# The first two levels of a block inversion on 64x64 diagonal blocks, two stored one above the other

## The edit

The four tiles of a round (d, h) are kept as their two diagonal blocks of 64x64, one above the other, in [128, 4*64] instead of [128, 4*128]. Levels 0 and 1 use matmuls of 64x64 on these, upper and lower half by turns, and VectorE and ScalarE take both d and both heads in one step. The transposes become matmuls against a 64x64 identity. Level 1's Z goes into the full Z by two copies, one per half; the rest of Z is zeroed once at the start, and one corner of it again at the first own rounds. GpSimd expands 16x16 blocks into 64 columns instead of 128.

```diff
@@ storage and masks
-            level_s = a.sb("level", [P, 2, LEVELS, P])
+            level_s = a.sb("level", [P, 2, END, HD])
...
-            Z, X = ([a.sb(f"{m}{s}", [P, 2, 2 * P]) for s in range(SZ)] for m in "ZX")
-            T = [[a.sb(f"T{i}{d}", [P, 2 * P]) for d in D2] for i in R2]
+            Z = [a.sb(f"Z{s}", [P, 2, 2, P]) for s in range(SZ)]
+            ZB, X = ([a.sb(f"{m}{s}", [P, 4 * HD]) for s in range(SZ)] for m in ("ZB", "X"))
+            T = [a.sb(f"T{i}", [P, 4 * HD]) for i in R2]
...
-            INV = [[a.ps(f"INV{i}{d}") for d in D2] for i in R2]
+            INV = [[a.ps(f"INV{m}{i}") for m in "TX"] for i in R2]
+            T_ps, X_ps = ([INV[i][m][:, 0:4 * HD] for i in R2] for m in range(2))
+            corner_ps, Z_ps = ([INV[i][m][:, 4 * HD:8 * HD] for i in R2] for m in range(2))
@@ gpsimd
                             if r >= SZ:
-                                pool.wait_ge(pe_scan.sem, pe_scan.value(r - SZ, "u_1"))
...
+                                pool.wait_ge(pe_level.sem, pe_level.whole((r - SZ) // 2 + 1))
+                            pool_turn.done(pool.tensor_tensor(
+                                ZB[r % SZ][:, :].rearrange("p (c b i) -> p c b i", c=4, i=BLOCK),
...
+                            if first_own(r):
...
+                                pool.memset(Z[r % SZ][half(0), 1, :, half(1)], 0.0).then_inc(z_zeroed, 1)
...
+                    for tile in Z:
+                        pool.memset(tile[:], 0.0).then_inc(z_zeroed, 1)
@@ scalar, level
+                                if n < END - 1:
+                                    act_level.done(act.activation(ZB[r % SZ][:, :], Z_ps[i], ACT.Copy), m, f"Z{n}_{i}")
+                                else:
...
+                                    for h in range(2):
+                                        q = half(h)
+                                        act_level.done(act.activation(Z[r % SZ][q, :, :, q], by_head(Z_ps[i])[q], ACT.Copy),
+                                                       m, f"Z{n}_{i}{h}")
@@ vector, level
+                            if part == "T" and n < END:
...
+                                mask = (level_s[:, :, n, :] if own(r) else level_s[:, 0:1, n, :].broadcast_to([P, 2, HD]))\
+                                    .unsqueeze(2).broadcast_to([P, 2, 2, HD])
+                                dve_level.done(dve.tensor_tensor(by_head(T[i][:, :]), by_head(T_ps[i]), mask, ALU.mult),
+                                               m, f"T{n}_{i}")
+                            if part == "X":
+                                xs = X[r % SZ][:, :]
+                                dve_level.done(dve.tensor_tensor(xs, X_ps[i], xs, ALU.add), m, f"X{n}_{i}")
+                            if part == "T" and n == END:
+                                q, cols = (slice(0, P), slice(0, 2 * HD)) if own(r) else (second, slice(0, 4 * HD))
+                                dve_level.done(dve.tensor_copy(T[i][q, cols], T_ps[i][q, cols]), m, f"T{n}_{i}")
...
@@ tensor, turn
-                                    mm = pe.transpose(FR[0][:, head(2 * d + h)], Z[r % SZ][:, d, head(h)], id_s[:, :])
+                                    for q in (half(0), half(1)):
+                                        mm = pe.matmul(FR[0][q, quad(d, h)], ZB[r % SZ][q, quad(d, h)], id_s[q, q], start=True, stop=True)
@@ tensor, level
+                        tiles = [(d, h, q) for d in D2 for h in range(2) for q in (half(0), half(1))]
...
-                                            mm = pe.matmul(bank[:, head(h)], ab(r, d, h), xs(h), start=True, stop=True)
+                                    for d, h, q in tiles:
+                                        mm = pe.matmul(T_ps[i][q, quad(d, h)], ab(r, d, h)[q, q], xs[q, quad(d, h)],
+                                                       start=True, stop=True)
...
-                                        mm = pe.matmul(bank[:, head(2 + h)], zs(h), tile[:, head(h)], start=True, stop=True)
+                                for d, h, q in tiles:
+                                    mm = pe.matmul(X_ps[i][q, quad(d, h)], zb[q, quad(d, h)], t[q, quad(d, h)],
+                                                   start=True, stop=True)
...
-                                        mm = pe.transpose(bank[:, head(h)], xs(h), id_s[:, :])
+                                for d, h, q in tiles:
+                                    mm = pe.matmul(Z_ps[i][q, quad(d, h)], xs[q, quad(d, h)], id_s[q, q], start=True, stop=True)
```

More of the change, by code:

```diff
@@ L1176, in __init__ @@
         self.causal = a.sb("causal", [P, 2, 2, P])
-        self.same, self.eye = a.sb("same", [P, P]), a.sb("eye", [SOLVED, BLOCK * BLOCK])
+        self.same, self.eye = a.sb("same", [P, HD]), a.sb("eye", [SOLVED, BLOCK * BLOCK])
         self.slots = a.sb("abk", [P, FIRST_SLOTS * 16 * P])
@@ L1274, in x @@
         return scaled.pre[q, pair_of(r, d), "abk".index(name), cols]
-    TABLES = 16 * 2
+    TABLES = 16 * 4
     tables_in, masks_in, zeroed, entered, fetched = (
@@ L1281, in recurrence, with corner @@
     same = lambda names: [names] * NR
+    quad = lambda d, h: slice((2 * d + h) * HD, (2 * d + h + 1) * HD)
+    def corner(r, d, h):
+        return quad(0 if own(r) else d, h)
     pe_front = Steps(sem("pe_front"), rounds(["head0", "head1"], ["head0_0", "head1_0", "head0_1", "head1_1"]))
@@ L1293, in recurrence @@
     END = LEVELS - 1
-    both = [f"{i}{d}" for i in R2 for d in D2]
+    z_zeroed = sem("z_zeroed")
+    first_own = lambda r: own(r) and not own(r - SZ)
+    zeroed_for = lambda r: SZ + r - PP * SLOTS_PRE + 1
     pairs = lambda names: [names] * NM
     pe_level = Steps(sem("pe_level"), pairs([
[L1297 to L1302, removed]
+        *(f"{m}{n}_{i}" for n in range(END) for m in ("T", "X", "Z") for i in R2),
+        *(f"{m}{END}_{i}" for m in ("T", "Z") for i in R2)]))
+    corners = lambda m: D2 if own_pair(m) else (0,)
+    dve_level = Steps(sem("dve_level"), [[
+        *(f"{m}{n}_{i}" for n in range(END) for m in ("T", "X") for i in R2),
+        *(f"T{END}_{i}" for i in R2), *(f"Z{END}_{i}{d}" for i in R2 for d in corners(m))] for m in range(NM)])
+    act_level = Steps(sem("act_level"), pairs([
+        *(f"Z{n}_{i}" for n in range(END - 1) for i in R2), *(f"Z{END - 1}_{i}{h}" for i in R2 for h in range(2))]))
     pe_scan = Steps(sem("pe_scan"), same([f"{m}_{d}" for m in ("p", "u", "ys") for d in D2]))
@@ L1396, in mask_front @@
         if n == 0 and r == 0:
-            dve.wait_ge(masks_in, 16 * 3)
+            dve.wait_ge(masks_in, 16 * 4)
         if n == 0 and r >= SL:
@@ L1482, in load_masks @@
     def load_masks(sp):
-        for tile, src in ((causal_s, at["causal"].rearrange("d a p n -> p d a n")), (same_s, at["same_block"]), (eye_s, at["eye"])):
-            sp.dma_start(tile[:], src).then_inc(masks_in, 16)
+        for tile, src in ((causal_s[:], at["causal"].rearrange("d a p n -> p d a n")), (eye_s[:], at["eye"]),
+                          *((same_s[half(h), :], at["same_block"][half(h), half(h)]) for h in range(2))):
+            sp.dma_start(tile, src).then_inc(masks_in, 16)
     begin = Begin(load_masks,
@@ L1493, in run @@
             a = Arena(nc, stage, "rw")
-            level_s = a.sb("level", [P, 2, LEVELS, P])
+            level_s = a.sb("level", [P, 2, END, HD])
             abk_s.extend(a.sb(f"abk{s}", [P, 2, 2, 4 * P]) for s in range(FIRST_SLOTS, SL))
             bk_s = [a.sb(f"bk{s}", [P, 2, 2, P]) for s in range(SZ)]
-            Z, X = ([a.sb(f"{m}{s}", [P, 2, 2 * P]) for s in range(SZ)] for m in "ZX")
-            T = [[a.sb(f"T{i}{d}", [P, 2 * P]) for d in D2] for i in R2]
+            Z = [a.sb(f"Z{s}", [P, 2, 2, P]) for s in range(SZ)]
+            ZB, X = ([a.sb(f"{m}{s}", [P, 4 * HD]) for s in range(SZ)] for m in ("ZB", "X"))
+            T = [a.sb(f"T{i}", [P, 4 * HD]) for i in R2]
+            by_head = lambda ap: ap.rearrange("p (d h n) -> p d h n", d=2, h=2)
             p_s, u_s = ([a.sb(f"{m}{d}", [P, P]) for d in D2] for m in "pu")
@@ L1509, in _ @@
                     for d in D2:
-                        sp.dma_start(level_s[:, d, :, :], at["levels"][d].rearrange("l p n -> p l n")).then_inc(tables_in, 16)
+                        for q in (half(0), half(1)):
+                            sp.dma_start(level_s[q, d, :, :], at["levels"][d][0:END, q, q].rearrange("l p n -> p l n"))\
+                                .then_inc(tables_in, 16)
                     def scan(r, n):
@@ L1529, in turn @@
                             if r >= SZ:
-                                pool.wait_ge(pe_scan.sem, pe_scan.value(r - SZ, "u_1"))
[L1531 to L1535, removed]
+                                pool.wait_ge(pe_level.sem, pe_level.whole((r - SZ) // 2 + 1))
+                            pool_turn.done(pool.tensor_tensor(
+                                ZB[r % SZ][:, :].rearrange("p (c b i) -> p c b i", c=4, i=BLOCK),
```

(110 more changed lines are left out.)

## What the kernel has to compute

```python
def step(S, inp):
    r_t, w_t, k_t, v_t, a_t, b_t = inp
    sa = jnp.einsum('bhvk,bhk->bhv', S, a_t)
    S = S * w_t[:, :, None, :] + sa[..., None] * b_t[:, :, None, :] + v_t[..., None] * k_t[:, :, None, :]
    return S, jnp.einsum('bhvk,bhk->bhv', S, r_t)
...
for d, rev in enumerate((False, True)):
    y = y + rwkv7_scan(hs(r), hs(decay[:, :, d]), hs(k_dir[:, :, d]), hs(v), -kk, kk * hs(a[:, :, d]), rev)
```

## Baseline

| | |
|---|---|
| time, median of 3 (lowest to highest) | 1021.72 us (1021.64 to 1084.09) |
| profiled execution, its time / span of its slowest core | 1022.28 us / 1020.5 us |
| spans of the 8 cores | 1014.1 to 1020.5 us |
| TensorE matmul (PE), whole span | 874.4 us, 86% |
| TensorE weight load (PEld) | 797.3 us, 78% |
| VectorE (DVE) | 639.1 us, 63% |
| ScalarE (ACT) | 394.4 us, 39% |
| recurrence's levels (steps on INV) | first at 428.1 us, last at 685.8 us |

### Its profile

How to read it: one execution, slowest core, us unless ns; L and a number is a source line. 1 busy time by engine, 2 the same in 40 slices (tenths; PEclk the granted TensorE clock), 3 DMA queues, 4 the chain that set the end, 5 groups by cost and what they waited for, 6 DMA issues and landing times. The chain is left out here.

```text
span 1020.5 us, 16771 instructions; the slowest of 8 cores (1014.1 to 1020.5 us)
## 1 busy us (share of the span) xinstructions
PE 874.4 (86%) x6646; PEld 797.3 (78%) x6646; DVE 639.1 (63%) x1381; ACT 394.4 (39%) x731; POOL 118.4 (12%) x94
## 2 busy tenths in 40 slices
PE   5899998888167867778999989988999799999995
PEld 4799987878134435467888878987999799999995
DVE  5733686657375564766677787642868686666444
ACT  4423444244237233023333322323645464444441
POOL 4311132123111010000000000000000100000001
PEclk9999999999559888889999999995999989999998
DMA  6514232341701000111111110210565446655651
GB/s 155 146 41 156 101 110 108 112 137 53 177 28 29 13 16 24 43 31 30 30 30 30 29 30 22 74 70 21 186 185 167 144 146 185 182 186 168 198 176 42
DMA packets 60413, 97.26 MB, mean 95 GB/s; under 512 B 26864, under 2 KB 37680, under 8 KB 60208
## 3 DMA queue, kind: packets, MB, share of 16 engines
q1 hardware_dynamic: 60176, 95.67, 31.8%
q0 software_dynamic: 160, 0.52, 0.3%
HBM read 82.67 MB, written 13.50 MB: 94 GB/s over the span
## 5 line engine op out<-in xcount | busy, mean ns | idle before, releaser
L87 PE MATMUL fi_b<-fi_h_hi,fi_whi 128*128 128x256 f32 x480 | 139.8, 291 | 9.1 <-DVE fi_h_lo L2013 9.1
L87 PE MATMUL pr_u_ps<-pr_h_hi,pr_whi 128*128 128x258 f32 x456 | 134.6, 295 | 8.1 <-DVE pr_wlo L813 7.1
L87 PE MATMUL fi_b<-fi_h_hi,fi_wlo 128*128 128x256 f32 x480 | 137.9, 287 | 0.0
L87 PE MATMUL fi_b<-fi_h_lo,fi_whi 128*128 128x256 f32 x480 | 137.9, 287 | 0.0
L87 PE MATMUL pr_u_ps<-pr_h_lo,pr_whi 128*128 128x258 f32 x456 | 129.8, 285 | 0.0
L87 PE MATMUL pr_u_ps<-pr_h_hi,pr_wlo 128*128 128x258 f32 x456 | 129.6, 284 | 0.0
L2003 DVE TENSOR_TENSOR fi_wlo<-spare,fi_whi 128x1024 fp32r<-128x1024 f32 (+1 forms) x100 | 119.3, 1197 | 12.9 <-ACT fi_whi L1907 9.8
L1907 ACT ACTIVATE fi_whi<-spare 128x1024 fp32r<-128x1024 f32 (+1 forms) x100 | 103.2, 1034 | 27.7 <-PE fi_b L87 22.9
L87 PEld LDWEIGHTS fi_b<-fi_h_hi,fi_whi 128*128 128x128 f32 x480 | 94.3, 196 | 10.6 <-issue 5.8
L87 PEld LDWEIGHTS pr_u_ps<-pr_h_hi,pr_whi 128*128 128x128 f32 x456 | 87.3, 192 | 11.6 <-DVE pr_wlo L813 7.6
L87 PEld LDWEIGHTS fi_b<-fi_h_hi,fi_wlo 128*128 128x128 f32 x480 | 94.6, 197 | 0.0
(11 more groups left out here) (321 smaller groups left out, 1992.5 us busy)
## 6 DMA issues: line engine op xcount, KB each, us to landing
spare<-w_rest SPq DMA_DIRECT2D x92, 512.0 KB, 3.9
pr_w<-w_in SPq DMA_DIRECT2D x21, 512.0 KB, 4.8
uT<-branches SPq DMA_DIRECT2D x9, 512.0 KB, 3.1
pp_work<-xT SPq DMA_DIRECT2D x16, 258.0 KB, 4.3
blocks_a<-rf_abk SPq DMA_DIRECT2D x12, 256.0 KB, 2.4
spare<-w_rest SPq DMA_DIRECT2D x8, 384.0 KB, 3.9
blocks_a<-rw_abk SPq DMA_DIRECT2D x8, 256.0 KB, 2.4
rf_abk<-uT SPq DMA_DIRECT2D x14, 128.0 KB, 2.3
```

Of the source, the lines that this page charges most:

```text
L87: mm = pe.matmul(out, w[a](k), x[b](k), start=start and k == 0 and part == 0, stop=stop and k == kt - 1 and part == 2)
```

## Forecast, written ahead of the run

TensorE was taken to bound the recurrence. Some 1.05 us a pair, 10.5 us in ten pairs, plus 8 us in the first pair, less 1 to 2 us for fills, made about 17 us: 1004 us, between 988 and 1018.

## Measured

About level: a run takes 0.44% more time than it did.

| | before | after |
|---|---|---|
| time, median (lowest to highest) of 20 executions each | 1022.93 us (1019.78 to 1090.17) | 1029.57 us (1019.14 to 1076.7) |
| ratio, 95% interval | | 1.0044 (1.0023 to 1.0064) |
| profiled execution: time / span of its slowest core | 1022.28 / 1020.5 us | 1024.45 / 1022.2 us |
| mean span of its 8 cores (fastest to slowest) | 1018.0 us (1014.1 to 1020.5) | 1013.2 us (1005.0 to 1022.2) |
| over executions (21 of the kernel before, timed beside the experiments, and 16): span of the mean core | 1015.7 us | 1014.3 us |

The kernel became slower by 0.4%, a small loss that is clear of noise. But the mean core did not: it became faster by 1.4 us over executions, and by 4.8 us if the two profiled executions are compared, of which that of the kernel before had a slow mean core.

A forecast was written before the change was run, and what follows sets the result against it.

The forecast's parts named there:

- the prediction's sum: Whole kernel: 10.5 us saved in ten pairs, 8 us in the first pair, 1 to 2 us given back; about 17 us.
- TensorE bounds the recurrence, so the sum goes by its time.: Recurrence: TensorE's matmuls busy 37.61 of 40 us, VectorE 27.14; halved VectorE work counts only where TensorE waits.
- 32 instructions on 64x64 at 0.040 us, 1.28 us a part.: T and X of the levels, 1.84 us before: opposite quarters overlap, four parts save 0.56 us each, 2.24 us a pair.
- two Z: Z in each pair: 8 transposes become 32 instructions, 0.40 us more, twice.
- the turns: Turn of X, once a pair: the same trade as Z, about 0.4 us more.
- The prediction's way to a larger gain: TensorE's 64x64 matmuls: alternating every two instructions overlaps fully, 0.033 us each, gain near 35 us; no chance given.
- The first pair, which has no scan to fill its waits, gets shorter by an estimated 8 us.: First pair of rounds: VectorE's T and X steps halve in number, 33 us of its time, shortening this pair by 8 us.
- Four fills of Z give 1 to 2 us back.: Ahead of the first turn: four added fills of Z lose 1 to 2 us of the gain.
- The way to slower that the prediction named: Halves sharing a PSUM bank: no overlap, 0.067 us an instruction, 2.14 us a part, to 1070 us; any slowdown 0.06.

## Looking back

### Why the prediction was wrong

The prediction said 1004 us, a gain of 18 us; the kernel took 1029.57 us, by the ratio of executions a loss of 0.4%. The main cause is the start of the recurrence. In the first two of its ten pairs of rounds TensorE waits for blocks that travel through DRAM, so shorter matmuls win little there. The change delayed these blocks (TensorE was idle for 13.9 instead of 10.8 us), and with shorter work between its waits TensorE ran 24.8 instead of 10.7 us at 1.2 GHz. The two pairs took 57.0 instead of 53.3 us on the mean core, where the prediction's sum had them shorter by some 8.6 us (8 and twice 1.05, less 1.5): that is 12 of the 22 us that it missed. With TensorE's waits there filled with idle matmuls the changed kernel took 1015.91 us, with the new masks and fills moved out of the blocks' way 1023.82 us, and with both 1008.2 us, 1.1% below the kernel before. The same idle matmuls gave the kernel before nothing (1023.37 against 1022.33 us).

**"TensorE bounds the recurrence, so the sum goes by its time."** Right for eight of ten pairs, which fell from 226.2 to 218.2 us on the mean core. It was read from a stretch of 40 us in the middle, with 37.61 us of matmuls. The first two pairs look different: on core 2 of the kernel before matmuls fill 45.48 of the first 55 us.

**"32 instructions on 64x64 at 0.040 us, 1.28 us a part."** A part is T or X of a level, the two products, or Z, the turning back. The mechanism was right, opposite quarters overlap, and the estimate was too careful: a part took 1.08 us. By that term alone a pair should win some 2.5 us: T and X four times 0.76 us, less 0.2 us for each of two Z and 0.1 us for the turns. The eight pairs won 1.0 us each, as the prediction had it (1.05), but by luck, since two errors cancelled. The fourth pair went from 24.7 to 23.4 us on the even cores. What is missing was not in the sum. The first T of a pair fell by 0.6 us (1.9 to 1.3) and not by 0.76; TensorE's idle time in that pair grew from 1.6 to 2.1 us; and each change from 64x64 back to 128x128 costs 0.1 us, which the kernel before pays in few places and the changed one behind nearly every part. The prediction's way to a larger gain, 35 us if instructions that take turns overlap fully at 0.033 us each, had its condition met (0.034 us) and not its gain.

**"The first pair, which has no scan to fill its waits, gets shorter by an estimated 8 us."** This is the step that failed. Fewer VectorE steps don't shorten a wait that a transfer ends. Ahead of X, VectorE begins to solve the blocks of the next pair, and for these it waited: 4.25 us in the first pair on core 1 before, 6.58 us after. On the even cores that wait grew by 0.1 to 0.5 us only; there the blocks only started later, and the time at 1.2 GHz grew more, from 11.0 to 29.9 us on core 0. The first two pairs grew by 3.7 us together.

**"Four fills of Z give 1 to 2 us back."** Right as far as it went: TensorE waits 1.63 us for the first expanded blocks instead of 0.30. But the level masks, cut into four transfers, held the queue for 2.61 instead of 0.90 us ahead of the first blocks, and that was not in the sum.

**What the prediction left out: the clock.** That the clock falls where TensorE waits could be read before: on core 2 the granted clock was 0.86 in the first 55 us of the recurrence, behind a first wait of 6.44 us and with one of 4.14 in it. The change shortens the work between such waits: there the matmuls fell from 45.48 to 41.97 us and the clock to 0.75. The Trainium skill, "TensorE: Matmul & The Clock Gate", section "HAM oscillation — how this bites in real kernels", tells of a kernel in which the waits for transfers bring the clock down again and again; the traces here agree. The idle time by itself does not decide how long it stays down. With the masks and fills moved away TensorE was idle for 10.2 us in the first two pairs, less than before the change, and still ran 23.5 us of them at 1.2 GHz; and of the changed kernel's cores the one that was idle longest (18.4 us) had the least of it (12.8 us).

**And the metric takes the slowest core.** Over executions the mean core won 1.4 us, but the slowest core lost 4.3: it fell from 5 to almost 11 us behind. The prediction's sum has one core only. When the clock falls differs from core to core: at the lower clock in pairs 2 to 9 the eight cores spent 18.0 to 20.9 us before and 10.2 to 27.9 us after, and they took 225.6 to 227.2 us and 213.2 to 223.6 us. With both remedies the cores still lie 13.6 us apart (992.4 to 1006.0 us); which core falls when is left open.

The way to slower that the prediction named, halves that do not overlap in one PSUM bank, did not happen: the 32 instructions of a part took 1.08 us and not 2.14.

### What to carry to other kernels

Read the gain of a faster step from each stage by itself, above all where the pipeline fills: a stage that waits for a transfer gives little for shorter matmuls, and may lose time because TensorE, with less work between its waits, is granted the lower clock for longer (24.8 instead of 10.7 us here). What a change adds at a start (masks, fills, transfers in a queue that the critical blocks also use) is to be put behind the first use of that queue. In a kernel on eight cores look at the mean span beside the slowest, and over several executions: here the one fell by 1.4 us while the other rose by 4.3, and two single executions showed 4.8 and 1.7.

### What the runs showed of the hardware that was not expected

The lower clock can outlast the idleness by far. On core 2 of the changed kernel TensorE had matmuls for 16.96 of 17 us (470 to 487 us) and was granted 1.2 GHz throughout; behind a wait of 2.71 us shortly before, the full clock came back only after these 17 us. In what the Trainium skill says, "TensorE: Matmul & The Clock Gate", section "What's actually happening", activity releases the throttle; this stretch was busy by the profile and stayed at the lower level, so the two differ here, and the measurement decides. What distinguishes this stretch was not tried.

Going from 64x64 matmuls back to 128x128 costs about 0.1 us. In one own pair the same kind of product, two instructions with the state and the identity, takes until the next group 0.32 us behind 64x64 matmuls (623.10 to 623.42), and 0.23 us behind 128x128 ones (622.25 to 622.48 in the kernel before); over all cores, at the full clock, the medians are 0.32 and 0.22 us. The next group in the kernel before:

```profile
622.48 0.39 PE L1765 MATMUL rw_SN<-rw_u,rw_bk 128*128 128x128 f32 x2
```

The Trainium skill, "TensorEngine Tiling (Array Packing)", section "Key Properties", says that a change of the tiling mode drains the engine; the traces agree, and put a price on it.
